# Post-norm, gate, norm and transposes taken into the ending stage, by token tile and 512 columns

## What was changed

The post-norm or gate, the following norm and its transposes run inside the ending stage, per token tile and half of 512 columns: squares are taken from the banks or from X by halves, the root's table is loaded ahead by a small dummy root, and tile 0 goes through scaling while tile 1's last columns are still multiplied. Stages begin with `features` directly. The first mixer accumulates chunk 11 earlier, and its last chunk (15) is computed on TensorE alone, by 32 matmuls with one column each, two groups before and two after the router. The GpSimd broadcast of the bias waits for the first gather's lists, the first gate product of a pair stands before the overflow part, and the final norm is taken into ffn1; GpSimd no longer joins behind ffn1 before it loads the final gain. ffn0, odd and ffn1 change as even does.

```diff
+    def ada_columns_pe(e, n, fs):
+
+        w = ring.tile(1024, 512, "ada", n)
+        if fs[0] == 0:
+            bank.take(e, "ada", n, hold=True)
+            e.wait_ge(*at("w", "ada", n))
+        b = bank("ada", n)
+        for f in fs:
+            for k in range(8):
+                ins = e.matmul(b[:, f:f + 1], w[:, k, cols(f)], CS[:, ADA[n][3] + k:ADA[n][3] + k + 1], start=k == 0, stop=k == 7,
+                               skip_group_check=True)
+        if fs[-1] == 3:
+            ins.then_inc(*pe("ada summed", n))
+            pe.leave("w", "ada", n)
+            bank.drop("ada", n)
 
...
+    def root_table_act(e):
+
+        own(e, act)
+        e.activation(st[:, 63:64], EPSC[:, :], ACT.Sqrt).then_inc(*act())
...
+    def squares_act(e, base, t, hf, src, scratch, *to):
+        e.activation(scratch, src, ACT.Square, accum_out=st[:, base + 2 * hf + t:base + 2 * hf + t + 1]).then_inc(
+            *(act(to[0], "squares", t, hf) if to else act()))
+        if hf == 0:
+            own(e, act)
+            e.activation(st[:, base + 4 + t:base + 5 + t], st[:, base + t:base + t + 1], ACT.Identity, bias=EPSC[:, :],
+                         scale=1.0 / D).then_inc(*act())
+        else:
+            own(e, act)
+            e.activation(st[:, base + 8 + t:base + 9 + t], st[:, base + 2 + t:base + 3 + t], ACT.Sqrt,
+                         bias=st[:, base + 4 + t:base + 5 + t], scale=1.0 / D).then_inc(*act(*to))
+    def x_squares_act(e, f, tag, t):
         for hf in range(2):
+            e.wait_ge(*at(tag, "x", t, hf))
+            squares_act(e, 16, t, hf, X[:, t, half_of(hf)], f.XN[:, t, half_of(hf)], tag, "root", t)
+    def scale_dve(e, f, tag, t):
+        e.wait_ge(*at(tag, "root", t))
+        e.reciprocal(st[:, t:t + 1], st[:, 24 + t:25 + t]).then_inc(*dve())
+        own(e, dve)
         for hf in range(2):
+            o, i = f.XN[:, t, half_of(hf)], X[:, t, half_of(hf)]
+            if tag == "moe":
+                o = o.rearrange("q (k p) -> q k p", k=4)
+                i = X[:, t, :].rearrange("q (p k) -> q k p", k=8)[:, 4 * hf:4 * hf + 4, :]
+            e.tensor_scalar(o, i, st[:, t:t + 1], None, MUL).then_inc(*dve(tag, "xn", t, hf))
+    def norm_turn_pe(e, f, tag, t):
+        for hf in range(2):
+            b = bank.take(e, tag, "n", t, hf)
+            e.wait_ge(*at(tag, "xn", t, hf))
+            for j in range(4):
+                ins = e.transpose(b[:, cols(j)], f.XN[:, t, cols(4 * hf + j)], ident)
+            ins.then_inc(*pe(tag, "n", t, hf))
+    def norm_put_act(e, f, tag, slot, t, hf):
+        e.wait_ge(*at(tag, "n", t, hf))
+        e.wait_ge(*at(tag, "mod"))
+        for k in range(4 * hf, 4 * hf + 4):
+            e.activation(f.HT[:, k, cols(t)], bank(tag, "n", t, hf)[:, cols(k - 4 * hf)], ACT.Identity,
+                         bias=MOD[:, 2 * slot, k:k + 1], scale=MOD[:, 2 * slot + 1, k:k + 1]).then_inc(*act())
+        act.leave("bank", tag, "n", t, hf)
+        act.name(tag, "act", t)
+        act.name(tag, "act")
+    def norm_put_dve(e, f, tag, slot, t, hf):
+        e.wait_ge(*at(tag, "n", t, hf))
+        for k in range(4 * hf, 4 * hf + 4):
+            e.tensor_scalar(f.HT[:, k, cols(t)], bank(tag, "n", t, hf)[:, cols(k - 4 * hf)], MOD[:, 2 * slot + 1, k:k + 1],
+                            MOD[:, 2 * slot, k:k + 1], MUL, ADD).then_inc(*dve())
+        dve.leave("bank", tag, "n", t, hf)
+        dve.name(tag, "dve", t)
+        dve.name(tag, "dve")
+    def gated_dve(e, o, row, f, tag, hf, t):
+        hs = half_of(hf)
+        e.wait_ge(*at(o, hf, t))
+        e.tensor_tensor(f.XN[:, t, hs], bank(o, hf, t), GR[:, row, hs], MUL).then_inc(*dve())
+        dve.leave("bank", o, hf, t)
+        own(e, dve)
+        e.tensor_tensor(X[:, t, hs], X[:, t, hs], f.XN[:, t, hs], ADD).then_inc(*dve(tag, "x", t, hf))
+    def gated_norm_dve(e, o, row, f, tag, slot, between=()):
+        for hf, t in ((0, 0), (0, 1), (1, 0)):
+            for what in between[2 * hf + t:2 * hf + t + 1]:
+                what(e)
+            gated_dve(e, o, row, f, tag, hf, t)
+        scale_dve(e, f, tag, 0)
+        gated_dve(e, o, row, f, tag, 1, 1)
+        norm_put_dve(e, f, tag, slot, 0, 0)
+        scale_dve(e, f, tag, 1)
+        norm_put_dve(e, f, tag, slot, 1, 1)
+    def gated_norm_act(e, f, tag, slot):
+        root_table_act(e)
+        for t in range(2):
+            x_squares_act(e, f, tag, t)
+        norm_put_act(e, f, tag, slot, 0, 1)
+        norm_put_act(e, f, tag, slot, 1, 0)
+    def norm_pe(e, f, tag):
+        for t in range(2):
+            norm_turn_pe(e, f, tag, t)
+    def post_part_dve(e, o, row, f, hf, t):
+        e.wait_ge(*at(o, "squares", t, hf))
+        e.tensor_tensor(f.XN[:, t, half_of(hf)], bank(o, hf, t), GR[:, row, half_of(hf)], MUL).then_inc(*dve())
+        dve.leave("bank", o, hf, t)
+    def post_x_dve(e, o, f, tag, t):
+        e.wait_ge(*at(o, "root", t))
+        e.reciprocal(st[:, 2 + t:3 + t], st[:, 40 + t:41 + t]).then_inc(*dve())
+        own(e, dve)
+        for hf in range(2):
+            hs = half_of(hf)
+            e.scalar_tensor_tensor(out=X[:, t, hs], in0=f.XN[:, t, hs], scalar=st[:, 2 + t:3 + t], in1=X[:, t, hs], op0=MUL,
+                                   op1=ADD).then_inc(*dve(tag, "x", t, hf))
+    def post_norm_dve(e, o, row, f, tag, slot, between=(), last=None):
+        for hf, t in ((0, 0), (0, 1), (1, 0)):
+            for what in between[2 * hf + t:2 * hf + t + 1]:
+                what(e)
+            post_part_dve(e, o, row, f, hf, t)
+        post_x_dve(e, o, f, tag, 0)
+        scale_dve(e, f, tag, 0)
+        post_part_dve(e, o, row, f, 1, 1)
+        if last is not None:
+            last(e)
+        post_x_dve(e, o, f, tag, 1)
+        norm_put_dve(e, f, tag, slot, 0, 0)
+        scale_dve(e, f, tag, 1)
+        norm_put_dve(e, f, tag, slot, 1, 1)
+    def post_part_act(e, o, scratch, hf, t):
+        e.wait_ge(*at(o, hf, t))
+        squares_act(e, 32, t, hf, bank(o, hf, t), scratch, o, "root", t)
+        act.leave("bank", o, hf, t)
+    def post_norm_act(e, o, scratch, f, tag, slot):
+        root_table_act(e)
+        for hf, t in ((0, 0), (0, 1), (1, 0)):
+            post_part_act(e, o, scratch, hf, t)
+        x_squares_act(e, f, tag, 0)
+        post_part_act(e, o, scratch, 1, 1)
+        norm_put_act(e, f, tag, slot, 0, 1)
+        x_squares_act(e, f, tag, 1)
+        norm_put_act(e, f, tag, slot, 1, 0)
...
@@ first_pe @@
+        ada_sum_pe(e, 10)
...
         features(e, "OT1")
-        sums = iter((10, 11, 12, 13))
+        sums = iter((11, 12, 13, None))
 
         def step(e):
-            ada_sum_pe(e, next(sums))
+            n = next(sums)
+            if n is not None:
+                ada_sum_pe(e, n)
         out_pe(e, "out1", ((1024, 0),), F1.HT, step, step)
         ada_sum_pe(e, 14)
-        ada_sum_pe(e, 15)
+        norm_turn_pe(e, m.moe, "moe", 0)
+        ada_columns_pe(e, 15, (0, 1))
+        norm_turn_pe(e, m.moe, "moe", 1)
...
@@ first_act @@
         turned_act(e, "OT1", F1.HT, 8, lambda k: None if k < 4 else V("g_gla"))
-        out_act(e, "out1", F1.XN)
-        post_act(e, F1.XN, F1.O[:, 0, :], "post1")
+        post_norm_act(e, "out1", F1.O[:, 0, 0:512], m.moe, "moe", 1)
...
@@ first_dve @@
+        ada_put_dve(e, 10)
...
+        ada_acc_dve(e, 11, range(4))
...
             dve.name("hn1", t, "out")
+            if t == 0:
+                ada_acc_dve(e, 11, range(4, 6))
+        ada_acc_dve(e, 11, range(6, 8))
         turned_dve(e, "OT1", F1.HT, 8, lambda k: None if k < 4 else V("g_gla"))
-        for n in range(11, 16):
-            ada_step_dve(e, n)
-        ada_put_dve(e, 15)
-        post_dve(e, F1.XN, 1, "post1")
+
+        def open_slots(e):
+            ada_put_dve(e, 14)
+            dve.name("rows used")
+        post_norm_dve(e, "out1", 1, m.moe, "moe", 1, (lambda e: ada_step_dve(e, 12), lambda e: ada_step_dve(e, 13),
+                                                      lambda e: ada_step_dve(e, 14)), open_slots)
         end(dve, "dve", "first")
...
@@ pair_pe @@
         p = x[1]
         over = overs(e, x)
+        gate_up_pe(e, x, 0, 0)
         more(e, x, over, "pe", more_gather_pe)
-        gate_up_pe(e, x, 0, 0)
         gate_up_pe(e, x, 0, 1)
...
@@ moe_sync @@
         ring.use(6)
         for x in PAIRS:
-            pair_sync(e, x, at("end", "first", "dve"))
+            pair_sync(e, x, at("rows used"))
         rest(e, rest_sync, None, "sync")
...
@@ moe_pool @@
+        e.wait_ge(*at(PAIRS[0], "pg"))
...
@@ moe_pe @@
     def moe_pe(e):
-        norm_pe(e, FM, "moe")
-        features(e, "moe")
         e.wait_ge(sems["router_landed"], 48)
         for t in range(2):
+            e.wait_ge(*at("moe", "act", t))
+            e.wait_ge(*at("moe", "dve", t))
             b = bank.take(e, "router", t)
             for k in range(8):
                 ins = e.matmul(b[:, 0:32], FM.HT[:, k, cols(t)], FM.RW[:, k, :], start=k == 0, stop=k == 7, skip_group_check=True)
```

(130 more changed lines are left out.)

23 lines of the change are left out of this document (7 added, 16 removed).

## What the kernel has to compute

```python
h = rms_norm(x, g) * (1.0 + scale) + shift     # scale, shift, gate: silu(c) @ w_mod + b_mod
y = sublayer(h)                                # each ends in "@ w_out"
x = x + gate * rms_norm(y, g_post)             # first and second block (post-norm)
x = x + gate * y                               # third block
# order: first mixer, 32 experts (top 4), second mixer, even mixer, ffn0, odd mixer, ffn1
out = rms_norm(x, final_g)
```

## Baseline

| what | value |
|---|---|
| median of 3 runs (lowest to highest) | 2708.84 us (2707.24 to 2713.38) |
| profiled execution: time, span | 2711.11 us, 2709.1 us |
| TensorE busy (share of the span) | 2322.5 us (86%) |
| VectorE busy | 866.7 us (32%) |
| ScalarE busy | 397.2 us (15%) |
| DMA moved, mean rate | 655.46 MB, 242 GB/s |
| TensorE waited for expert weights (lines 1303, 1374; longest rows) | 54.2, 33.3 and 14.0 us |
| TensorE waited at its transposes for the scaled rows (line 660) | 31.6 + 14.8 + 13.6 + 7.6 us |

### One profiled run, no edit

One profiled execution on the slowest core, in us unless ns is written; L12 is line 12 of the kernel. 1 busy time (PEld: TensorE's weight loads), 2 busy tenths in 40 slices (PEclk: granted clock), 3 DMA queues, 4 the chain that ended last, 5 costly groups with the idle time before them and its releaser, 6 DMA issues. The chain is left out here.

```text
span 2709.1 us, 24757 instructions
## 1 busy us (share of the span) xinstructions
PE 2322.5 (86%) x9700; PEld 1345.9 (50%) x9700; DVE 866.7 (32%) x1718; ACT 397.2 (15%) x795; POOL 116.0 (4%) x81
## 2 busy tenths in 40 slices
PE   3978689988899888888869989878779998988998
PEld 2544434333333333333337678645648763646873
DVE  5536412221122111111236443643356301232301
ACT  1021211111111111111112311112221001221100
POOL 1000000000000000110000000000300000000000
PEclk9977689999999999999979998889889998989999
DMA  9552567899989999999976720555236443323441
GB/s 329 201 186 93 191 248 266 341 413 412 396 327 375 411 392 412 411 408 410 399 294 243 254 78 16 188 207 195 93 124 232 172 164 107 137 75 109 161 157 47
DMA packets 213260, 655.46 MB, mean 242 GB/s; under 512 B 8502, under 2 KB 13166, under 8 KB 196548
## 3 DMA queue, kind: packets, MB, share of 16 engines
q1 hardware_dynamic: 209840, 646.11, 63.0%
q0 software_dynamic: 1712, 3.60, 0.4%
q10 hardware_dynamic: 1540, 3.42, 0.3%
HBM read 652.05 MB, written 1.05 MB: 241 GB/s over the span
## 5 line engine op out<-in xcount | busy, mean ns | idle before, releaser
L1303 PE MATMUL ps<-w,XE 128*64 128x512 f32 x1536 | 360.5, 624 | 61.0 <-DMA w<-in_w_gate_up 54.2
L713 PE MATMUL ps<-HF,w 128*128 128x256 f32 x1408 | 312.0, 385 | 1.1 <-ACT HF L686 1.1
L713 PEld LDWEIGHTS ps<-HF,w 128*128 128x128 f32 x1408 | 271.3, 193 | 42.4 <-issue 3.2
L1303 PEld LDWEIGHTS ps<-w,XE 128*64 128x64 f32 x1536 | 125.6, 143 | 282.5 <-issue 275.8
L1333 DVE TENSOR_TENSOR T<-ps,BB 128x512 f32<-128x512 f32 x64 | 44.3, 692 | 642.0 <-PE ps L1303 642.0
L552 DVE SCALAR_TENSOR_TENSOR AUX<-w,CS,AUX 128x512 f32<-128x512 f32 x252 | 189.5, 752 | 8.9
L713 PE MATMUL ps<-HT,w 128*128 128x256 f32 (+1 forms) x656 | 153.8, 394 | 4.8 <-DVE dqk L2017 3.7
L1374 PE MATMUL ps<-GR,AT 128*64 128x512 f32 x256 | 125.0, 646 | 33.7 <-DMA AUX<-in_w_down 33.3
L729 PE MATMUL ps<-w,AF 128*128 128x512 f32 x352 | 151.6, 593 | 1.8 <-DVE AF L2609 1.8
L729 PE MATMUL ps<-w,HT 128*128 128x512 f32 (+1 forms) x352 | 149.6, 581 | 1.1 <-ACT HT L686 1.1
L713 PEld LDWEIGHTS ps<-HT,w 128*128 128x128 f32 (+1 forms) x656 | 126.9, 196 | 27.2 <-issue 6.2
(11 more groups left out here) (553 smaller groups left out, 2573.7 us busy)
## 6 DMA issues: line engine op xcount, KB each, us to landing
w<-in_w_gate_up SPq DMA_DIRECT2D x96, 2048.0 KB, 15.7
w<-in_w_down SPq DMA_DIRECT2D x32, 2048.0 KB, 18.7
w<-in_ada_w SPq DMA_DIRECT2D x24, 2048.0 KB, 8.0
w<-in_ffn_w_in SPq DMA_DIRECT2D x20, 2048.0 KB, 8.0
w<-in_w_in SPq DMA_DIRECT2D x17, 2048.0 KB, 10.6
GR<-in_w_gate_up SPq DMA_DIRECT2D x16, 2048.0 KB, 18.1
AUX<-in_w_gate_up SPq DMA_DIRECT2D x16, 2048.0 KB, 22.7
GR<-in_w_down SPq DMA_DIRECT2D x16, 2048.0 KB, 10.1
```

The lines of the kernel that those rows point to most:

```text
L713: ins = e.matmul(out_, w[:, k, c:c + n], HT[:, k, :], start=k == 0, stop=k == kc - 1, skip_group_check=True)
L1303: ins = e.matmul(b[j * n:j * n + n, :], FM.XE[:, side(x), 4 * kh + k, j * n:j * n + n], ring.tile(512, 1024, "gu", ex_, h, kh, x[0])[:, k, ...
```

## Forecast, written ahead of the run

It took idle TensorE gaps at stage boundaries, where VectorE and ScalarE work in turn, to lie on the path setting the end. Savings 18 + 10 + 6 + 16 + 5 = 55 us gave 2654 us, between 2636 and 2680.

## Timing with the edit

The kernel now needs 1.8% less time.

The changed kernel takes 2658.78 us (median of 4 runs, 2657.37 to 2663.23) beside 2709.16 us before on the same chip: ratio 0.9818, 95% interval 0.9804 to 0.9832, so 50.4 us or 1.8% less. The forecast was 2654 us. The profiled execution took 2657.76 us with a span of 2655.6.

A forecast was written before the change was run, and what follows sets the result against it.

The forecast's parts named there:

- its first term: First mixer's end, with the gather behind it: 18 us saved, from 16 and 4 less 2.
- the boundaries from the experts' end on: Stage boundaries behind the experts: one tile's norm runs under the last matmuls; terms 10, 6, 16 and 5 us.
- the first mixer's end: Post-norm, VectorE's last accumulation and following norm shorten by about 16 us; with gather and earlier accumulation 18.
- experts' end: Both tiles arrive together, but table load and gate product move beside the squares: 6 of 21.7 us back.
- second to even: Boundary from second to even: about 9.5 us stay of the 19.5, so 10 us saved.
- the three boundaries at which VectorE applies a gate: Each gate boundary halves to about 6.4 us, saving 5.5 us each, 16 for the three.
- the final norm: At the kernel's end, the final norm stops waiting for its late gain load: 5 us saved.
- even to ffn0: One of the gate boundaries, 11.9 us long: about 6.4 us stay, so 5.5 saved.
- the gather: Behind the router: its comparison, 2.41 us beside GpSimd's broadcast and 0.42 alone, and the following multiply save 4 us.
- the earlier accumulation: At the first mixer, accumulating earlier costs 2 us.
- The strongest way to slower: Last modulation chunk holds its weight slot past the router, delaying fourth expert tile some 25 us: 2720 us; slower, chance 0.04.

The follow-up runs named there:

- a second comparison: The changed kernel measured once more with no edit, beside the kernel before: 2661.26 us beside 2707.7, ratio 0.9824.

## Afterwards

### Why the prediction was right on the whole and wrong in its first term

Forecast were 2654 us and a gain of 55; measured were 2658.8 and 50.4, and 2661.3 with 46.4 in a second comparison.

**The main cause of the gain is the boundaries from the experts' end on, as forecast.** With these alone changed, and the first mixer's end, the start of the expert stage and the order in the pairs as before, the kernel took 2674.2 us beside 2710.7: 36.5 us of the some 50. In the traces the six gaps (between a stage's last product and the next one's first, and at last the end of the kernel) shrink from 93.9 to 59.5 us, by 34.4, where 37 were forecast. The single terms were near: experts' end 6 forecast, 5.3 measured; second to even 10 and 9.9; the three boundaries at which VectorE applies a gate 16 and 13.1 (3.3, 5.2, 4.7); the final norm 5 and 6.1. The reading behind them was that such a gap is one chain through ScalarE, VectorE and TensorE over two token tiles, of which one tile's work can go under the last matmuls. It held here, also at the ends of second and even, where VectorE still accumulates modulation chunks: it was done with them 14 and 15 us before the last product ended. At even to ffn0, where 5.5 us were forecast and 3.3 measured, 1.7 of the missing 2.2 us are in a chunk's sum ahead of ffn0's first product, which ran at a granted clock of 0.50 after the change and at 0.89 before.

For the final norm the forecast gave a reason that is only part of it, the late load of its gain. In the kernel before, VectorE waited 0.40 us for that load:

```profile
2702.22 2.48 DVE L2847 SCALAR_TENSOR_TENSOR X<-X,st,AUX 128x1024 f32<-128x1024 f32 x2 [0.40 <-DMA AUX<-in_final_g]
```

The 6.1 us come from the norm as a whole: tile 0 is now scaled at 2647.4 us, before the last product ends at 2648.5, and the work of tile 1 is all that follows. Issued as before, 2.1 us behind the last product and landing 4.1 us after that, the load would now be what the end waits for, an estimate from these two traces; so the shorter norm and the earlier load belong together.

**The step that failed is the first mixer's end: 18 us forecast, none measured.** The forecast took 16 from the shorter chain of post-norm, last accumulation and norm, 4 from the gather, less 2 for the earlier accumulation. With the later boundaries alone changed the kernel took 2674.2 us, and with the first mixer's end and the expert stage's start changed too, only the order in the pairs as before, 2676.1; with intervals of some 7 us to either side, 18 us are excluded and a few us either way are not. In the traces the first pair of experts has the first half of its gate product done at 336.6 us before and at 338.6 after. By terms: between the output product's last matmul and the router lie 23.8 us before and 21.8 after, 2.0 won instead of 16; from there to the first pair's half 42.5 and 41.0, 1.5 instead of 4; and the output product ended at 270.2 us before and at 275.9 after, 5.7 lost instead of 2, of which up to 5 can be chance, since it ended at 275.6 in another trace of the old code. Four things that stand in the diff and in the queues took the overlap back; three were tested:
- *VectorE is in order, and has an accumulation ahead of tile 0.* VectorE waited for chunk 14's weights until 269.55 us, its products and the sums behind them ran to 275.87, and only then did tile 0's last post-norm part start; the output product had ended at 275.85. So nothing of the chain from that part on ran under it. With that accumulation left out the part started 6.1 us before the product's end, and the norm was done 9.5 us behind it instead of 16.4.
- *The router's loads are issued behind the norm.* GpSimd joins the stage's end, which now contains the norm: the loads went out at 292.86 us instead of 284.05, and TensorE waited 6.76 us in front of the router, 5.4 of them after the norm was done. Issued earlier, the router came 16.5 us behind the output product instead of 21.8. With chunk 14 left out and the loads late, most of what the norm gained turned into this wait (10.78 us). The two are links of one chain, so each shows fully only with the other away; both at once was not tried.
- *Sums moved ahead of the recurrence delay it.* Chunk 10's sum stood in front of the gate product, 3.8 us of TensorE at a granted clock of 0.50; moved behind, the output product began at 240.4 us, where it begins at 242.2 to 244.5 in the five traces with the sum ahead.
- *The last chunk's one-column matmuls stand ahead of the ranks and the gather.* Each of the two groups behind the router takes TensorE 3.55 us at a granted clock of 0.50. The ranks began at 307.85 us with their input done at 306.66, the gather at 313.40 with its lists done at 311.99: by these rows some 2.6 us, an estimate, as no run took the groups away alone. With only the later boundaries changed, so without these groups, the way from the router to the first pair's half took 36.8 us instead of 41.0.

The forecast read the bodies of new helpers and their lengths, but not what stands ahead of them in each engine's order, nor whose wait contains the moved work. Also the gather's 4 us are a matter of when two things meet: VectorE's comparison for it took 2.41 us beside GpSimd's broadcast of the bias rows and 0.43 after the change; with the old code at this place, but the broadcast beginning later, it took 0.42 us as well.

**A gain was missed.** The diff puts a pair's first gate product ahead of the overflow part; the forecast gave it no term. With only this put back, the kernel took 2676.1 us, and at the second pair TensorE needed 27.2 us for what takes it 20.3 in the changed kernel: of the wait of 4.42 us for VectorE's lists 1.84 are left, and the granted clock there is 1.00, where it was 0.78 behind the wait. The three traces with the old order take 27.2 us there and the five with the new one 20.2 to 20.4.

**The strongest way to slower did not happen.** The forecast feared that the last modulation chunk, which holds its weight slot until after the router, would start the fourth expert tile and all behind it some 25 us later, and that the expert stage would end that much later. The chunk did hold its slot: the fourth expert tile was issued at 313.57 us instead of 275.49, and the two further slots had their loads issued at 313.98 and 314.90 instead of 283.49 and 283.90. But the queue had room to make it up: the DMA share was 0.78 in 320 to 560 us, where it had been 0.71, and 0.98 only behind that. The experts ended at 1386.3 us instead of 1394.0.

**That the sum still came out within 5 us is partly luck.** 18 us missing were offset by about 7 from the order in the pairs and by the second stage, which was 10 to 14 us shorter in the two traces of the changed kernel although its code up to the output product is unchanged. The two traces of the changed kernel differ there by some 4 us by the clock alone, and whether the rest belongs to the kernel is not settled: with one edit at the first mixer's end or in the pairs the stage took 367.6 to 368.9 us in three traces and 362.2 in a fourth, beside 371.9 before and 358.3 and 362.1 in the changed kernel.

### What to carry to other kernels

When work is pulled under the end of a stage, write down for each engine what stands ahead of it in that engine's order at that moment, and which loads and joins wait for the event that now includes it; a chain is only as short as its latest link, so undoing one link shows little in the time. Filling a wait in front of TensorE can be worth more than the wait, since the matmuls behind it can run at the lower clock (6.9 us won at a wait of 4.4, 4.7 of them in matmuls that ran faster). Differences of a few us in an unchanged stage, read from one trace each, should first be looked up in the granted clock.

### What the runs showed of the hardware

The granted clock is not a property of the kernel alone. After the same instructions and the same idle time of 0.9 us, 32 matmuls took 7.15 us at a granted clock of 1.00 in one execution of the changed kernel and 10.17 at 0.70 in another, and the second stage up to its output product 326.7 and 331.2 us. The Trainium skill, "TensorE: Matmul & The Clock Gate", section "What's actually happening", says that a gate passes half or all of the clock's pulses and that the point at which it changes varies from run to run of one kernel; the two executions agree with that.

A shorter idle gap did not make the next stage start faster: behind the gap of 10.6 us even's first 64 matmuls took 16.41 us at a granted clock of 0.85 (15.7 to 16.1 in the other traces with this gap), behind the old one of 20.5 us 14.06 at 1.00. This gives back 2.4 of the 9.9 us won there.

A load of 128 KB waits among the weights of the ring: the down bias landed 3.4 us after its issue at a DMA share of 0.56, and 7.4 us after it at 1.03. The Trainium skill, "DMA: Bandwidth & Descriptors", section "Issuing engines are not separate DMA queues", says that loads interleave on the same 16 engines whichever engine issues them; these two numbers agree.
